# Expert gates from one-hot patterns: the patterns made by two engines instead of three

### Which function is being tuned?

```python
def peer_route(h, w_q, sub_keys):
    ...
    i1 = jnp.take_along_axis(si[:, :, 0], ci // P_TOPK, axis=-1)
    i2 = jnp.take_along_axis(si[:, :, 1], ci % P_TOPK, axis=-1)
    experts = (i1 * P_N_KEYS + i2).reshape(t, P_HEADS * P_TOPK)
    gates = jax.nn.softmax(best, axis=-1).reshape(t, P_HEADS * P_TOPK)
    return experts, gates
...
        a = jnp.einsum('td,tkd->tk', hb, u_tab[eb])
        w = gb.astype(hb.dtype) * jax.nn.gelu(a, approximate=False)
        return jnp.einsum('tk,tkd->td', w, v_tab[eb])
```

### What does the change do?

VectorE compares four tokens' i1 in one instruction and makes three of the four weighted patterns. ScalarE makes the fourth as Relu(gate - gate * |i2 - iota|): one activation for the distance, one for the pattern, three groups ahead of the eviction that it stands beside. GpSimd makes no pattern.

```diff
@@ tensor, build_gates
-                    pe.wait_ge(oh_first, seen.upto(oh_first))
+                    pe.wait_ge(oh_last, seen.upto(oh_last))
                     pe.wait_ge(oh_ready, seen.upto(oh_ready))
@@ gpsimd: all of this is removed
-            def first_one_hots(i, last):
-                for g in range(2 * GROUPS):
-                    pool.wait_ge(oh_passed, seen.at(oh_passed, base + g - 2 + (2 * GROUPS * steps if last else 0)))
-                    pool.wait_ge(pool_chain, seen.upto(pool_chain))
...
-                    for j in range(2):
-                        ins = nc.gpsimd.tensor_scalar(onehot[:, g % 4, 0, 2 + j], iota, first_key[:, g % 4, j:j + 1], None,
-                                                      ALU.is_equal)
-                    ins.then_inc(oh_first, 1)
@@ scalar, build_gates
+            rounds, ahead, start = (tb1 - tb0) // 2, 3, tb0 * TB
+            def key_distance(g, t):
+                A(distance[:, g % 2], iota, ACT.Abs, bias=idxT[:, 1, bass.ds(t, 1)], scale=-1.0).then_inc(oh_distance, 1)
+            def last_one_hot(g, t):
+                act.wait_ge(oh_distance, seen.upto(oh_distance))
+                A(onehot[:, g % 4, 1, 3], distance[:, g % 2], ACT.Relu, bias=idxT[:, 2, bass.ds(t, 1)],
+                  scale=minus_gate[:, bass.ds(t, 1)]).then_inc(oh_last, 1)
+                act.wait_ge(oh_last, seen.upto(oh_last))
+            def move_gates(i, count):
                 for b in range(2):
                     act.wait_ge(g_stored[b], seen.at(g_stored[b], seen.n[g_stored[b]]))
                     seen.n[g_stored[b]] += 16
+                    for g in range(b * GROUPS, (b + 1) * GROUPS):
+                        if g < count:
+                            key_distance(g + ahead, i * (2 * TB) + (start + 4 * (g + ahead) + 3))
                         f = seen.bank(psum_A_full)
                         act.wait_ge(psum_A_full, seen.upto(psum_A_full, 1))
+                        A(g_buf[:, b, :, 4 * (g - b * GROUPS):4 * (g - b * GROUPS) + 4],
+                          psA[:, f, :].rearrange("p (t i) -> p i t", t=4), ACT.Copy).then_inc(psum_A_free, 1)
                         act.wait_ge(psum_A_free, seen.upto(psum_A_free, 1))
+                        if g < count:
+                            last_one_hot(g + ahead, i * (2 * TB) + (start + 4 * (g + ahead) + 3))
                     act.sem_inc(gates_full, 1)
+            A(minus_gate[:, start:tb1 * TB], idxT[:, 2, start:tb1 * TB], ACT.Copy, scale=-1.0).then_inc(act_chain, 1)
+            act.wait_ge(act_chain, seen.upto(act_chain))
+            for g in range(ahead):
+                key_distance(g, start + 4 * g + 3)
+                last_one_hot(g, start + 4 * g + 3)
...
@@ vector, build_gates
-                    V.tensor_tensor(onehot[:, g % 4, 0, 0:2], iota.unsqueeze(1).broadcast_to([P, 2, P]),
-                                    idxT[:, 0, bass.ds(t, 2)].unsqueeze(2).broadcast_to([P, 2, P]), ALU.is_equal)
-                    for j in range(4):
+                    V.tensor_tensor(onehot[:, g % 4, 0, 0:4], iota.unsqueeze(1).broadcast_to([P, 4, P]),
+                                    idxT[:, 0, bass.ds(t, 4)].unsqueeze(2).broadcast_to([P, 4, P]), ALU.is_equal)
+                    for j in range(3):
                         ins = V.tensor_scalar(onehot[:, g % 4, 1, j], iota, idxT[:, 1, bass.ds(t + j, 1)],
                                               idxT[:, 2, bass.ds(t + j, 1)], ALU.is_equal, ALU.mult)
```

More of the change, by code:

```diff
@@ L178, in build_program @@
     act_chain = semaphore("act_chain")
-    pool_chain = semaphore("pool_chain")
     dve_chain = semaphore("dve_chain")
@@ L247, in build_program @@
     oh_ready = semaphore("oh_ready")
-    oh_first = semaphore("oh_first")
+    oh_last = semaphore("oh_last")
+    oh_distance = semaphore("oh_distance")
     oh_passed = semaphore("oh_passed")
@@ L281, in build_program @@
     small = place("small", [P, 160])
-    first_key = place("first_key", [P, 4, 2])
     ident2 = place("ident2", [P, HALF])
@@ L384, in build_program @@
     idxT = in_r("idxT", 58112, [P, 3, T])
+    distance = in_r("distance", 56320, [P, 2, P])
+    minus_gate = in_r("minus_gate", 49152, [P, T])
     onehot = in_r("onehot", 0, [P, 4, 2, 4, P])
@@ L893, in build_gates @@
             with pe.Fori(0, (tb1 - tb0) // 2) as i:
-                seen.enter(i, {oh_ready: 2 * GROUPS, oh_first: 2 * GROUPS, psum_A_free: 2 * GROUPS})
+                seen.enter(i, {oh_ready: 2 * GROUPS, oh_last: 2 * GROUPS, psum_A_free: 2 * GROUPS})
                 for g in range(2 * GROUPS):
-                    pe.wait_ge(oh_first, seen.upto(oh_first))
+                    pe.wait_ge(oh_last, seen.upto(oh_last))
                     pe.wait_ge(oh_ready, seen.upto(oh_ready))
@@ L1543, in build_gates @@
             tb0, tb1 = gate_blocks(l)
-            with act.Fori(0, (tb1 - tb0) // 2) as i:
-                seen.enter(i, {psum_A_full: 2 * GROUPS, psum_A_free: 2 * GROUPS, g_stored[0]: 16, g_stored[1]: 16})
+            rounds, ahead, start = (tb1 - tb0) // 2, 3, tb0 * TB
[7 more added lines that the diff above has]
+            def move_gates(i, count):
                 for b in range(2):
@@ L1549, in build_gates @@
                     seen.n[g_stored[b]] += 16
-                    for g in range(GROUPS):
+                    for g in range(b * GROUPS, (b + 1) * GROUPS):
+                        if g < count:
+                            key_distance(g + ahead, i * (2 * TB) + (start + 4 * (g + ahead) + 3))
                         f = seen.bank(psum_A_full)
                         act.wait_ge(psum_A_full, seen.upto(psum_A_full, 1))
-                        A(g_buf[:, b, :, 4 * g:4 * g + 4],
-                                        psA[:, f, :].rearrange("p (t i) -> p i t", t=4), ACT.Copy).then_inc(psum_A_free, 1)
+                        A(g_buf[:, b, :, 4 * (g - b * GROUPS):4 * (g - b * GROUPS) + 4],
+                          psA[:, f, :].rearrange("p (t i) -> p i t", t=4), ACT.Copy).then_inc(psum_A_free, 1)
                         act.wait_ge(psum_A_free, seen.upto(psum_A_free, 1))
+                        if g < count:
+                            last_one_hot(g + ahead, i * (2 * TB) + (start + 4 * (g + ahead) + 3))
                     act.sem_inc(gates_full, 1)
-            seen.leave((tb1 - tb0) // 2)
+            A(minus_gate[:, start:tb1 * TB], idxT[:, 2, start:tb1 * TB], ACT.Copy, scale=-1.0).then_inc(act_chain, 1)
[3 more added lines that the diff above has]
+                last_one_hot(g, start + 4 * g + 3)
+            with act.Fori(0, rounds - 1) as i:
+                seen.enter(i, {psum_A_full: 2 * GROUPS, psum_A_free: 2 * GROUPS, oh_distance: 2 * GROUPS, oh_last: 2 * GROUPS,
+                               g_stored[0]: 16, g_stored[1]: 16})
+                move_gates(i, 2 * GROUPS)
+            seen.leave(rounds - 1)
+            move_gates(rounds - 1, 2 * GROUPS - ahead)
         def experts(l):
```

### What did one profiled run look like?

The page is one execution under the profiler, slowest core; times in us unless marked ns, Lnnn a source line. Parts: engine busy times, 40 slices in busy tenths (PEclk is TensorE's granted clock), DMA queues, the critical chain, the costliest instruction groups (busy, mean ns, idle before and its releaser), DMA issues. The chain is left out here.

```text
span 4748.3 us, 68020 instructions
## 1 busy us (share of the span) xinstructions
PE 4088.8 (86%) x22885; PEld 3537.4 (74%) x22885; DVE 3641.2 (77%) x7170; ACT 1752.8 (37%) x3127; POOL 1135.6 (24%) x1190
## 2 busy tenths in 40 slices
PE   6967876799879999999999967688682799999998
PEld 5966434699768888888888857533462799999998
DVE  3158566489989999999999932834499899999998
ACT  3222642210334444444444332254321444444443
POOL 0000000000774343344443300000003723333332
PEclk8965988895899999999999988599896999999999
DMA  4110112114569999999999911000121799999997
GB/s 163 54 36 27 36 54 88 32 50 133 160 218 373 371 375 376 374 380 374 380 376 369 374 54 32 1 17 0 58 67 43 239 371 372 372 374 374 374 372 283
DMA packets 246331, 1018.03 MB, mean 214 GB/s; under 512 B 16976, under 2 KB 115376, under 8 KB 145984
## 3 DMA queue, kind: packets, MB, share of 16 engines
q0 software_dynamic: 85824, 602.70, 32.8%
q1 hardware_dynamic: 160320, 413.17, 24.5%
HBM read 963.31 MB, written 52.43 MB: 214 GB/s over the span
## 5 line engine op out<-in xcount | busy, mean ns | idle before, releaser
L475 PE MATMUL psA<-h_hi,split_hi 128*128 128x448 f32 (+3 forms) x2816 | 984.9, 350 | 163.0 <-DVE h_lo L1684 64.6
L1187 POOL DMA_INDIRECT rows<-rows,pick_i x512 | 794.6, 1552 | 1155.1 <-DVE y_tok L2219 644.1
L1666 DVE TENSOR_TENSOR split_lo<-raw,split_hi 128x1024 fp32r<-128x1024 f32 x596 | 727.9, 1221 | 388.9 <-ACT split_hi L1228 386.8
L475 PE MATMUL psA<-h_lo,split_hi 128*128 128x448 f32 (+3 forms) x2816 | 965.1, 343 | 0.0
L475 PE MATMUL psA<-h_hi,split_lo 128*128 128x448 f32 (+3 forms) x2816 | 965.1, 343 | 0.0
L1228 ACT ACTIVATE split_hi<-raw 128x1024 fp32r<-128x1024 f32 x596 | 628.2, 1054 | 403.1 <-PE psV L475 172.5
L475 PEld LDWEIGHTS psA<-h_hi,split_hi 128*128 128x128 f32 x2816 | 533.5, 189 | 240.8 <-issue 121.4
L2207 DVE CUSTOM_DVE_ANT_1 rows<-rows,h_wide 128x1024 f32<-128x1024 f32 x512 | 624.5, 1220 | 9.2 <-DMA rows<-rows,pick_i 6.8
L2219 DVE SCALAR_TENSOR_TENSOR y_tok<-rows,pick_w,y_tok 128x1024 f32<-128x1024 f32 x444 | 569.0, 1281 | 5.9
L475 PEld LDWEIGHTS psA<-h_lo,split_hi 128*128 128x128 f32 x2816 | 534.3, 190 | 35.7
L475 PEld LDWEIGHTS psA<-h_hi,split_lo 128*128 128x128 f32 x2816 | 533.0, 189 | 37.2
(11 more groups left out here) (301 smaller groups left out, 6704.5 us busy)
## 6 DMA issues: line engine op xcount, KB each, us to landing
raw<-expert_pairs SPq DMA_DIRECT2D x256, 1024.0 KB, 7.2
gates<-g_buf SPq DMA_DIRECT2D x24, 2048.0 KB, 8.7
raw<-tiles SPq DMA_DIRECT2D x84, 512.0 KB, 3.5
raw<-mod_tiles SPq DMA_DIRECT2D x80, 512.0 KB, 3.5
g_in<-gates POOLq DMA_DIRECT2D x32, 896.0 KB, 9.0
g_in<-gates POOLq DMA_DIRECT2D x32, 640.0 KB, 5.8
mod_w<-mod_pairs SPq DMA_DIRECT2D x8, 1024.0 KB, 17.8
rows<-rows,pick_i POOLq DMA_INDIRECT x512, 8.5
```

The lines of the kernel that those rows point to most:

```text
L475: ins = nc.tensor.matmul(out_, lhsT, rhs, start=start, stop=stop)
L1187: nc.gpsimd.indirect_dma_start(rows[l][:, b, :], None, (rows0, rows1)[l], bass.IndirectOffsetOnAxis(pick_i[:, u:u + 1], 0))\
L1666: V.tensor_tensor(split_lo[:, n % SPLIT].rearrange("p k n -> p (k n)"), raw[:, n % RAW, :], split_hi[:, n % SPLIT].rearrange("p k n -> p ( ...
```

### How long did it take before?

| | |
|---|---|
| time, median of 3 (lowest to highest) | 4752.36 us (4748.3 to 4754.61) |
| the profiled execution: own time, span | 4750.15 us, 4748.3 us |
| TensorE, VectorE, ScalarE, GpSimd busy | 86%, 77%, 37%, 24% of the span |
| first and last start of a pattern matmul | 1225.9 us, 3754.8 us |
| evictions of gates (L1553) | 192, 597 ns each |
| last start of an eviction in layer one | 1389.8 us |

### What happened to the run time?

The edit cost 1.0% of the run time.

The kernel got slower: 4802.34 us (median; 4796.83 to 4810.11) against 4753.48 us, a ratio of 1.0104 with a 95% interval of 1.0086 to 1.0122. The forecast was 4744 us.

A forecast was written before the change was run, and what follows sets the result against it. ScalarE, at 1.31 us of activations plus two 0.05 us waits (1.42 us a group), would bound the gates just above VectorE's 1.38; against 1.47 that saves 6 us in layer one and 2 in layer two, giving 4744 us, range 4733 to 4772.

The forecast's parts named there:

- The pace before was VectorE's, 1.47 us a group: While the gates are built, VectorE works without a gap and sets 1.47 us a group; ScalarE waits 0.87 us for TensorE.
- VectorE's own work hardly shrinks: In VectorE's group, one weighting falls away (about -0.28 us) and the compare grows from 0.41 to about 0.69 us (+0.28).
- VectorE gains by GpSimd's idleness, and would need 1.38 us: Sharing with GpSimd seems to cost VectorE about 0.03 us per weighting; alone it would need about 1.38 us a group.
- The distance takes 0.31 us, the pattern 0.40: ScalarE's new activations per group: distance 0.31 us, pattern 0.31 plus 0.09 for a scale from memory.
- Each wait of ScalarE on itself costs 0.05 us with its addresses: Two waits of ScalarE on itself per group, addresses computed behind them, estimated at 0.05 us each.
- The sum: ScalarE at 1.42 us a group against 1.47: layer one 6 us, layer two 2 us, together 8 us, to 4744 us.
- The strongest way to a slower kernel: ScalarE's waits on itself cost 0.15 us each: 1.61 us a group, 4779 us; slower by over 0.2% given 0.29.

### Why was the prediction wrong?

The measured cause: ScalarE, which had 0.87 us of slack in a group of 1.47 us, was given two more activations per group and became the slowest engine at 1.76 us. Two waits on its own last instruction now stand in its chain: a new one behind the pattern, and the one behind the eviction, which was there before and was hidden by the slack. Behind them are gaps of 0.38 us in all, in which the register work for the next address and count stands exposed; of this, 0.31 us went with constants in its place. With ScalarE's rounds written out, so that these are constants, the kernel took 4749.21 us in place of 4802.34, at 1.44 us a group; with the loop and its registers kept but the waits made late, it took 4733.16 us, at 1.36.

Point by point:

- **The pace before was VectorE's, 1.47 us a group.** Right for layer one (1.46 on average over the stretch; TensorE waited 33.7 us there for VectorE's last weighting). Layer two took 1.42, so less was to be had there, and TensorE's waits ended with GpSimd's patterns (20.5 us in 74 waits), though VectorE was busy without a gap as well.
- **VectorE's own work hardly shrinks.** Right. The compare of four tokens took 0.69 us, 0.28 more than that of two, and the weighting that fell away was worth 0.28 on average.
- **VectorE gains by GpSimd's idleness, and would need 1.38 us.** Right: 1.37 us in the changed kernel with ScalarE's fourth pattern left out. With GpSimd's patterns left out of the kernel before, four weightings took 1.02 in place of 1.13 us and the whole kernel 4735.74 us against 4750.77. The 0.03 us for each weighting was an average: in layer one two of four took 0.39 us and two 0.33 to 0.34. On this the Trainium skill, SBUF — State Buffer, Who interferes with whom, says that a VectorE instruction with two SBUF inputs contends with a GpSimd instruction that reads SBUF, and that VectorE in a two-port mode contends with GpSimd, whichever issues first blocking the other for its whole length. The trace agrees that they interfere and not on how: the slowed weightings lost 0.05 us beside GpSimd instructions of 0.66 us, and the compare with its two inputs lost nothing (0.34 us from its start to the next start with GpSimd and without). The measurement decides here.
- **The distance takes 0.31 us, the pattern 0.40.** The step that was mis-sized first. They took 0.40 and 0.49. The base was an activation of the same shape at 0.31 us, without an operand per partition from memory. The distance has one (its bias), which was not counted; the pattern has two (bias and scale), of which one was. For the distance it did no harm, since its last 0.09 us overlap the eviction; the pattern's 0.09 us are in the group. The Trainium skill, ScalarE: Activation LUTs, What ACT_TABLE_LOAD costs, gives 186 ns plus 0.833 ns an element, 93 ns for each pointer operand, and 93 ns of overlap between neighbours. For 128 elements that makes an estimate of 386 and 479 ns; the trace agrees within 15 ns (401 and 493), and on the overlap too (the distance of 0.40 us overlaps the eviction by 0.09).
- **Each wait of ScalarE on itself costs 0.05 us with its addresses.** The step that failed. They cost 0.24 us behind the eviction and 0.14 us behind the pattern, 0.38 in place of 0.10. With constants behind them they cost 0.03 and 0.04. The 0.05 us was an estimate that rested on no row. It was near the price with constants and left almost nothing for the register work. The waits also took the overlap of neighbouring activations away: with late waits the pattern started 0.49 us after the eviction's start and the distance 0.39 us after the pattern's, with waits at once and constants 0.61 and 0.53, with waits at once and registers 0.82 and 0.63. The recorded register instructions account for 0.11 us of the 0.24 (35 and 74 ns), the bare wait for 0.03; what fills the last 0.10 I can't say, nor how addresses and counts share it, since the run with constants removed both.
- **The sum.** Forecast: 0.31 + 0.60 + 0.40 + 0.10, which is 1.41 and was written as 1.42 us, for a kernel 8 us faster. Measured: 0.31 + 0.58 + 0.49 + 0.38 = 1.76 us. Averaged over the stretches, the last round with its constants included, it was 1.73 and 1.70 us: 30.1 us more than before in layer one and 21.7 in layer two, together 51.8 where the span grew by 51.3.
- **The strongest way to a slower kernel.** The prediction named this mechanism as a rival: waits on itself that are dearer because the registers of the next address are computed only behind them, at 0.15 us each, for 4779 us. It was the one that happened; the two waits averaged 0.19, and the pattern added 0.09. What failed was its weight: a slower kernel was given a chance of 0.29, and the range ended at 4772 us. ScalarE's margin against VectorE was a few hundredths of a microsecond, smaller than the error in any of its terms.

The waits with their register work were the loss, not the sharing out of work. With late waits the same division gains some 17 us on the kernel before (ratio 0.9965, 0.9951 to 0.9979), since VectorE's 1.37 us is then the limit: 15.6 us of it in the gates' stretches, 274.1 to 258.4 us. With ScalarE's two activations left out after the first four groups, the gates took 257.9 us, so the longer compare and GpSimd's absence cost nothing.

### What carries over to other kernels?

Before work is moved onto an engine with slack, add up that engine's whole chain in a group, with the gap behind each wait on itself; inside a loop with register addresses the gap was 0.14 to 0.24 us, with constants 0.03 to 0.04, and either way the overlap with the next activation (0.09 us here) is lost. If the margin against the next engine is smaller than the error of a term, as here, the sum can't tell a faster kernel from a slower one. Put such a wait later (more buffers, a count of the group before), and the register work can run while the activations already queued are busy: 1.36 in place of 1.73 us a group here. When the traced kernel has a round outside its loop, compare its pace with the loop's: here 1.45 against 1.76 us pointed to the cause, and the rounds written out confirmed it.

### What did the runs show of the hardware?

- Register work in ScalarE's queue was hidden while an activation was busy, and exposed behind a wait that was still open: the same 160 instructions of 74 ns stood in a kernel with 1.76 us a group and in one with 1.37. Where 35 and 74 ns of it are recorded, the gap was 0.24 us against 0.03 with constants.
- A wait of ScalarE on its own last activation, with constants behind it, put the next start 0.12 to 0.14 us later than without such a wait (0.61 against 0.49 us, 0.53 against 0.39): a gap of 0.03 to 0.04 us and the overlap lost.
- Four of VectorE's comparisons with a scalar multiply (128 x 128, fp32) took 1.13 us beside a busy GpSimd and 1.02 us without. In layer one two of the four lasted 0.39 us in place of 0.34 and the others lost nothing, while the two-input compare kept its 0.34 us from start to start.
